# The first two weight units of the encoder block take each tile of x together, and two row blocks are prepared by halves between the tiles

## What was changed

Unit 1 joins unit 0 in `up_first`: from the second tile on each tile of `gained` meets both units (tile 0 meets unit 1 right after tile 1 has met unit 0), 4 matmuls a tile where there were 2, in four PSUM banks. `up_direct` starts with result 4. Unit 1 is loaded in two halves, as unit 0 is, and the four halves stand between the tiles of x. The row blocks are prepared in the order of `ROWS_AT`, a list of (block, chunk): blocks 0 and 5 first, chunk by chunk between the tiles, then 2, 1, 3, 4, 6. All residues of row blocks now count on one semaphore; they were all on DVE before too. On ACT the first four weight pieces are rounded behind the row factors, where they stood ahead of them.

```diff
+ROWS_AT = ((0, 0), (5, 0), (0, 1), (5, 1), (2, 0), (2, 1), (1, 0), (1, 1), (3, 0), (3, 1), (4, 0), (4, 1), (6, 0), (6, 1))
+
+TWO_ROWS = [m for m, chunk in ROWS_AT if len(ROW_SUMS[m]) > 1 and chunk == 0]
...
-            load_rows(0)
-            sp.dma_start(w_raw[:, 0, 0:PIECE], a["weights"][0][:, 0:PIECE]).then_inc(first_loaded, 16)
-            load_rows(1)
-            sp.dma_start(w_raw[:, 0, PIECE:UNIT], a["weights"][0][:, PIECE:UNIT]).then_inc(w_loaded[0], 16)
-            for k in range(2, KT):
+            for k in range(KT):
                 load_rows(k)
-            for f in range(1, F_UNITS):
+                if k < 2:
+                    sp.dma_start(w_raw[:, k, 0:PIECE], a["weights"][k][:, 0:PIECE]).then_inc(first_loaded[k], 16)
+                elif 3 <= k < 5:
+                    sp.dma_start(w_raw[:, k - 3, PIECE:UNIT],
+                                 a["weights"][k - 3][:, PIECE:UNIT]).then_inc(w_loaded[k - 3], 16)
+            for f in range(2, F_UNITS):
...
-                pe.wait_ge(first_loaded, 16)
+                def meet(s, k):
+                    if k == 0:
+                        pe.wait_ge(first_loaded[s], 16)
+                    elif k == KT // 2:
+                        f_raw_wait(pe, s)
+                    for half in range(2):
+                        mm = nc.tensor.matmul(bank(2 * s + half)[:, 0:HN], w_raw[:, s, k * P:(k + 1) * P],
+                                              gained[:, k, half * HN:(half + 1) * HN], start=k == 0, stop=k == KT - 1)
+                    return mm
...
                 for k in range(KT):
...
                     pe.wait_ge(gained_done[k // (KT // 2)], k % (KT // 2) + 1)
...
+                    mm = meet(0, k)
+                    if k == KT - 1:
+                        mm.then_inc(direct_done, 2)
+                    if k == 1:
+                        meet(1, 0)
+                    if k >= 1:
+                        mm = meet(1, k)
                 mm.then_inc(direct_done, 2)
...
-            for n in range(2, len(DIRECT)):
+            for n in range(4, len(DIRECT)):
                 up_direct(n)
...
             first_squares(0)
-            round_rows_1(0)
+            round_rows_1(4)
             first_squares(1)
             first_squares(2)
...
             first_squares(3)
-            round_rows_1(1)
             round_rows_1(2)
-            round_rows_1(3)
             row_deviation()
             load_table(ACT.Silu)
-            round_pieces(4)
             round_rows_1(4)
             act.wait_ge(rstd_spread, 1)
             copy(rstd1[:], ps[:, 6 * BANK:6 * BANK + LOC], rstd_done)
+            round_pieces(4)
+            round_rows_1(2)
...
             gate_silu(0, 1)
             round_pieces(F_CUT)
-            round_rows_1(5)
+            round_rows_1(2)
             gate_silu(0, 0)
...
-            for k in range(5):
-                gain_rows(k)
-            own_row_lo(0)
+            gain_rows(0)
+            gain_rows(1)
+            sum_rows(5, range(1))
+            own_row_lo(1)
+            gain_rows(2)
+            own_row_lo(1)
+            gain_rows(3)
+            sum_rows(5, range(1, 2))
+            gain_rows(4)
+            own_row_lo(1)
             gain_rows(5)
+            own_row_lo(1)
             add_first_squares(1)
             gain_rows(6)
             gain_rows(7)
             add_first_squares(2)
-            sum_rows(1)
-            sum_rows(3)
             add_first_squares(3)
             end_first_squares()
-            own_row_lo(1)
+            own_row_lo(2)
+            sum_rows(1)
+            first_factors()
+            sum_rows(3)
             own_row_lo(2)
             make_sums(2)
-            first_factors()
             sum_rows(4)
-            own_row_lo(3)
+            own_row_lo(2)
             dve.wait_ge(rstd_done, 1)
             for n in range(4):
                 take_direct(n)
-            own_row_lo(4)
+            own_row_lo(2)
             make_sums(6)
-            sum_rows(5)
             take_direct(4)
             take_direct(5)
             sum_rows(6)
-            own_row_lo(5)
             take_direct(6)
             take_direct(7)
...
                     if (g, i) == (1, 1):
-                        own_row_lo(6)
+                        own_row_lo(2)
```

More of the change, by code:

```diff
@@ L538, in row_lo_wait @@
         def row_lo_wait(engine, m, chunk):
-            mine = [n for n in range(STRASSEN) if (n in ROW_LO_VECTOR) == (m in ROW_LO_VECTOR)]
-            engine.wait_ge(s_lo_dve if m in ROW_LO_VECTOR else s_lo_pool, 2 * mine.index(m) + chunk + 1)
+            engine.wait_ge(s_lo_done, ROWS_AT.index((m, chunk)) + 1)
         def whole_rows(m, chunk):
@@ L549, in whole_rows @@
             return t[:, 2 * chunk:2 * chunk + 2, :]
[L551 to L556, removed]
         def cut_piece(pool, p):
@@ L734, in up_first @@
             def up_first():
-                pe.wait_ge(first_loaded, 16)
+                def meet(s, k):
[7 more added lines that the diff above has]
+                    return mm
                 for k in range(KT):
-                    if k == KT // 2:
-                        f_raw_wait(pe, 0)
                     pe.wait_ge(gained_done[k // (KT // 2)], k % (KT // 2) + 1)
-                    for half in range(2):
-                        mm = nc.tensor.matmul(bank(half)[:, 0:HN], w_raw[:, 0, k * P:(k + 1) * P],
-                                              gained[:, k, half * HN:(half + 1) * HN], start=k == 0, stop=k == KT - 1)
+                    mm = meet(0, k)
[5 more added lines that the diff above has]
+                        mm = meet(1, k)
                 mm.then_inc(direct_done, 2)
@@ L1246, in begin_results, with round_rows_1 @@
                 e.then_inc(first_done, 1)
-            def round_rows_1(m):
-                for chunk in range(2):
+            rows_rounded = [0]
+            def round_rows_1(count):
+                for m, chunk in ROWS_AT[rows_rounded[0]:rows_rounded[0] + count]:
                     if m in TWO_ROWS:
@@ L1634, in make_sums, with sum_rows @@
                 sums_made[0] = max(sums_made[0], min(n, len(ALL_PIECES)))
-            def sum_rows(m):
+            def sum_rows(m, chunks=range(2)):
                 first, op, second = ROW_SUMS[m]
@@ L1642, in sum_rows @@
                     row_lo_wait(dve, TWO_ROWS[i - 3], 1)
-                for c in range(2):
+                for c in chunks:
                     s = slice(2 * c, 2 * c + 2)
@@ L1690, in hidden_product, with own_row_lo @@
                                         ALU.mult).then_inc(prod_done, 1)
-            def own_row_lo(m):
-                for chunk in range(2):
-                    cut_rows(nc.vector, dve, m, chunk, s_lo_dve)
+            rows_cut = [0]
+            def own_row_lo(count):
+                for m, chunk in ROWS_AT[rows_cut[0]:rows_cut[0] + count]:
+                    rows_cut[0] += 1
+                    dve.wait_ge(s_hi_done, rows_cut[0])
+                    s = slice(2 * chunk, 2 * chunk + 2)
+                    cut(s_lo[:, m, s, :], whole_rows(m, chunk), s_hi[:, m, s, :], s_lo_done)
             def gain_rows(k):
```

14 lines of the change are left out of this document (3 added, 11 removed).

## The program it belongs to

```python
x = x + 0.5 * swiglu_ffn(rms_norm(x, ffn1_norm[l]), ffn1_w_up[l], ffn1_w_down[l])

def rms_norm(x, g):
    y = xf * lax.rsqrt(jnp.mean(xf * xf, axis=-1, keepdims=True) + EPS)
    return (y * g.astype(jnp.float32)).astype(x.dtype)

def swiglu_ffn(h, w_up, w_down):
    a, b = jnp.split(h @ w_up, 2, axis=-1)
    return (jax.nn.silu(a) * b) @ w_down
```

## Where the time went without the edit

| what | us |
|---|---|
| median of 3 runs | 765.29 (765.23 to 766.53) |
| the profiled execution, its own time | 764.93 |
| its span on the slowest core (core 3) | 763.1 |
| spans of the 8 cores | 761.3 to 763.1 |
| PE busy on core 3 | 749.7 (98%) |
| DVE busy | 641.2 (84%) |
| ACT busy | 397.1 (52%) |
| POOL busy | 320.7 (42%) |

### One profiled run, no edit

One profiled execution on the slowest core, in us unless ns is written; L12 is line 12 of the kernel. 1 busy time (PEld: TensorE's weight loads), 2 busy tenths in 40 slices (PEclk: granted clock), 3 DMA queues, 4 the chain that ended last, 5 costly groups with the idle time before them and its releaser, 6 DMA issues.

```text
span 763.1 us, 11868 instructions; the slowest of 8 cores (761.3 to 763.1 us)
## 1 busy us (share of the span) xinstructions
PE 749.7 (98%) x4414; PEld 680.4 (89%) x4414; DVE 641.2 (84%) x885; ACT 397.1 (52%) x631; POOL 320.7 (42%) x220
## 2 busy tenths in 40 slices
PE   7999999999999999999999999999999999999996
PEld 5789999999999999999999998999877677678885
DVE  4889999988989898989896788799567898799996
ACT  3644464434444444343434354651456677688885
POOL 0348897877686868686868500100001210000000
PEclk9999999999999999999999999999999999999999
DMA  8357140404040404030413295693039978899992
GB/s 255 108 149 223 43 154 14 166 1 166 2 149 18 143 25 138 29 138 30 133 34 119 75 260 200 227 308 134 27 104 315 305 269 296 288 314 325 323 317 87
DMA packets 41697, 122.29 MB, mean 160 GB/s; under 512 B 3880, under 2 KB 4008, under 8 KB 41384
## 3 DMA queue, kind: packets, MB, share of 16 engines
q1 hardware_dynamic: 38304, 111.95, 45.2%
q10 hardware_dynamic: 3336, 9.59, 4.1%
HBM read 121.00 MB, written 3.15 MB: 163 GB/s over the span
## 4 chain that ended last, share of the span: by engine, by line
PE 76%; DVE 11%; issue 3%; POOL 3%; DMA 3%; ACT 3%; SPq 0%; DVEq 0%; ACTq 0%
PE ps L674 23%; PE ps L676 23%; PE ps L675 23%; DVE w_lo L497 3%; POOL f_lo L561 2%; PE ps L861 2%; PE ps L730 2%; ACT w_hi L1169 1%; DMA x<-x_in 1%; DMA bias<-bias_rows 1%; PE ps L1099 1%; DVE s_lo L555 1%; DMA w_raw<-weights 1%; DVE sums_b L1632 1%; DVE probs L1889 1%
## 5 line engine op out<-in xcount | busy, mean ns | idle before, releaser
L674 PE MATMUL ps<-s_hi,f_hi 128*128 128x320 f32 x560 | 173.0, 309 | 0.0
L676 PE MATMUL ps<-s_hi,f_lo 128*128 128x320 f32 x560 | 172.8, 309 | 0.0
L675 PE MATMUL ps<-s_lo,f_hi 128*128 128x320 f32 x560 | 172.8, 309 | 0.0
L561 POOL TENSOR_TENSOR f_lo<-w_raw,f_hi 128x512 fp32r<-128x512 f32 x84 | 122.4, 1470 | 22.2 <-ACT f_hi L1178 22.2
L674 PE MATMUL ps<-hid_hi,f_hi 128*128 128x320 f32 x352 | 109.5, 311 | 0.2 <-DVE up_value L1665 0.2
L676 PE MATMUL ps<-hid_hi,f_lo 128*128 128x320 f32 x352 | 108.6, 309 | 0.0
L675 PE MATMUL ps<-hid_lo,f_hi 128*128 128x320 f32 x352 | 108.6, 309 | 0.0
L674 PEld LDWEIGHTS ps<-s_hi,f_hi 128*128 128x128 f32 x560 | 105.1, 188 | 0.1
L675 PEld LDWEIGHTS ps<-s_lo,f_hi 128*128 128x128 f32 x560 | 105.1, 188 | 0.1
L676 PEld LDWEIGHTS ps<-s_hi,f_lo 128*128 128x128 f32 x560 | 105.1, 188 | 0.0
L497 DVE TENSOR_TENSOR w_lo<-w_raw,w_hi 128x1024 fp32r<-128x1024 f32 x75 | 94.0, 1272 | 6.6 <-ACT w_hi L1169 5.3
(11 more groups left out here) (231 smaller groups left out, 1536.9 us busy)
## 6 DMA issues: line engine op xcount, KB each, us to landing
w_raw<-weights SPq DMA_DIRECT2D x153, 512.0 KB, 6.7
w_wide<-weights SPq DMA_DIRECT2D x54, 512.0 KB, 9.9
x<-x_in SPq DMA_DIRECT2D x8, 320.0 KB, 8.8
bias_rows<-rel_ext ACTq DMA_DIRECT2D x1, 2560.0 KB
bias<-bias_rows ACTq DMA_DIRECT2D x8, 320.0 KB, 7.8
gates<-b_gate ACTq DMA_DIRECT2D x1, 1536.0 KB, 13.3
mem_tok<-mem_in ACTq DMA_DIRECT2D x1, 1024.0 KB, 7.0
w_raw<-weights SPq DMA_DIRECT2D x2, 256.0 KB, 5.3
```

The costliest lines, as they stand in the source:

```text
L561: nc.gpsimd.tensor_tensor(f_lo[:, f_slot(p), :], whole_piece(p)[0], f_hi[:, f_slot(p), :].bitcast(F32), ALU.subtract).then_inc(f_lo_done, 1)
L674: nc.tensor.matmul(dst, sh, mh, start=start, stop=False)
L675: nc.tensor.matmul(dst, sh, ml, start=False, stop=False)
L676: return nc.tensor.matmul(dst, sl, mh, start=False, stop=stop)
```

## Measured

Run time stayed within half a per cent, down by 0.17%.

The changed kernel takes 764.17 us (median of the 15 executions compared) against 765.49 of the kernel before: ratio 0.9983, 95% interval 0.9976 to 0.999, so some 1.3 us faster. A second series (e5) gave 0.999 (0.998 to 1.0), an interval that just reaches no change. The forecast was 762.8 in a range of 761.8 to 765.2: the direction came, with half the size, and the time lies above the 763.8 that the prediction had named as its sign of being wrong.

What follows compares the result with a forecast made beforehand. The start was taken as bound by loads of x, with DVE up to the hidden product second. Slowest core 763.1 to 760.5 (-2.6), profiled 764.93 to 762.3, plus 0.36 for the median and 0.1 for small waits: 762.8, range 761.8 to 765.2.

Steps and rivals of the forecast that it cites:

- PE's part: Unit 1's 32 passes fill PE's waits for tiles; PE reaches row totals at 24.6 (core 3) and 25.65 (core 4).
- rival (d): Unit 1's first half lands late and PE stands some tenths on core 3; counted inside the forecast's 0.66.
- The shift to the end: A shift of the row totals carries to the end: core 3 3.3 us earlier, core 4 2.0.
- Tiles and squares: No tile late for PE; DVE and ACT end the last add of squares at 24.7, core 3 waiting some 0.2.
- Rival (a): Row totals wait for the squares, whose chain ends at 27.1; slowest core gains 1.0, time 764.3; chance 0.13.
- DVE up to the hidden product: Second bound: 22.8 us of work as before, from 24.7 to 47.5, so DVE keeps up with PE's shift.
- Rival (c): DVE and POOL block each other from 33 to 46 us; slower beyond 5.2 us paid by DVE, up to 770.0; chance 0.09.
- ACT: Roundings of blocks 0 and 5 (0.72 each) lie in waits for tiles; weight pieces start about 32, none wanted before 44.0.
- rival (b): Gain absorbed later: loads or POOL's pieces of groups 1 and 2 set the pace and PE waits; 765.3; chance 0.12.
- The sum: Core 3 ends at 759.8, core 4 at 760.5; the slowest core goes from 763.1 to 760.5, -2.6.

Runs made afterwards that it cites:

- e5: The changed kernel run once more with no edit; ratio 0.999 (0.998 to 1.0) to the kernel before.
- e11: Changed kernel with row totals and spread factors in the middle of results 4 and 5 and mem_in and rel_ext loaded early; die mean 761.02.
- e9: Changed kernel with the mem_in and rel_ext loads put behind the first silu on ACT; die mean 759.86, kernel before 762.11.
- e12: e11 with block 6's two residues on POOL in place of DVE; die mean 762.38.
- e1: Changed kernel with row totals and spread factors in the middle of results 4 and 5; die mean 761.46, kernel before 761.91.
- e2: Changed kernel with the sums of row blocks 1 and 3 put back between the squares; die mean 761.73.
- e8: e6 with four quarter units loaded and tile 0 meeting both units before tile 1; die mean 761.83.
- e10: e6 with DVE's two residues of block 6 left out (that part of the sum wrong); die mean 761.87, e6 761.98.
- e6: The same kernel as e1, run again: row totals and spread factors in the middle of results 4 and 5; ratio 1.0002 to the changed kernel.
- e3: Kernel before with only the changed loads and up_first; cores 0 and 1 take 765.4 and 766.9 (762.6 and 762.8 before).
- e7: Changed kernel with the residues of blocks 0 and 5 moved behind the last add of squares on DVE; ratio 1.002.

## Afterwards

### Why the prediction was right in direction and too large

- **PE's part**: the mechanism was right. No hole is left behind tile 1 on any core, and unit 1's first half is late on none (rival (d)). The size of the start was off: core 3 was expected at its row totals at 24.8 and came at 25.83, since it now had the hole at tile 1 that the earlier trace rows showed on core 4. In the trace of before, DVE's gain of tile 1 started at 8.1 to 8.9 us on six of the eight cores and at 7.33 on core 3; the forecast took one core's luck as its place.
- **The shift to the end**: that core 3 still ended at the predicted 759.8 is luck. Its row totals moved by 2.25 us and its end by 3.3; the other 1.1 come from PE's waits for `w_lo` and `stat` behind 500 us, which fell from 2.4 to 1.3 on this core. Over the cores of both kernels these waits lie between 1.2 and 3.1. In the mean of eight cores the row totals moved by 2.04 and the end by 1.68.
- **Tiles and squares**: the tiles were in time for PE. The chain of squares ran from tile 5 on as forecast, but tile 5's gain started at 14.9 to 16.5 us over the eight cores, where the forecast had the tile at 15.5 (16.4 on core 3, 16.2 on core 0). On core 3 the last add ended at 25.8 in place of 24.7, and PE, itself late, lost nothing by it; on core 0, where PE was early, the wait was 1.44 in place of 0.2. The term that was wrong is the price of such a wait: it costs itself and, mostly, another 1.7 through the clock. Rival (a) holds, on one core of eight here (a second waits 0.28) and two of eight in e5. Core 0, not core 4, set 761.8. Without it core 2 would have, with 761.4: it waited 0.85 for x and 1.1 for `stat` at 602 us.
- **DVE up to the hidden product**: the step that took 22.8 us over from before, because the instructions are as many, failed. From the last add to the end of the hidden product DVE worked 24.6 us without a wait, since the slowed pairs lose 4.5 beside POOL and had lost 2.6. The prediction had seen 1.2 of these. Rival (c)'s mechanism is there: the hidden product starts up to 3.65 us behind the first sum product, where the forecast made that 47.5 - 1.55 - 44.0 = 1.95. PE doesn't wait for it yet. It does at 4.6 (e11), so the point from which (c) costs something is 1.7 to 2.7 us over the forecast, not the 5.2 that the prediction put.
- **ACT**: this step failed outright. Its list was followed for the roundings and not for the two loads behind them, which stand in the sum at nothing, unnamed, although the move of block 6's rounding ahead of them is part of the change. They went out 3.6 us later, into the weights of group 2, and the wait for x at 80 us is theirs: on cores 0 to 3, none of the 12 traces with the loads early has it (e9, e11, e12), and 15 of the 32 with the change's place for them do (the change, e1, e2, e5 to e8, e10). It stays when DVE is relieved (one core of four in e10, as in e6). This is rival (b), a loss later, by a transfer that the prediction didn't name.
- **The sum**: of 2.6, 1.3 was measured. By the prediction's own measure, which asks for less than 763.8, that is no change, to which it gave 0.20; only the narrower interval of 15 executions shows the direction. Moving the two loads gave the four cores 2.3 in all against the kernel before, near what was forecast. Of its 1.1 to 1.5 over the change, PE's waits at 80 us explain 0.3 (the profile after, mean of these four cores) to 0.8 (e5). The rest is open.

### What to carry to other kernels

When an instruction moves on an engine's list, look for the loads that the same queue issues behind it: they move too, and may land where other loads are. A head start is worth what the narrowest follower leaves of it, so find each follower's lag and the point from which it bites, on every core: the time is that of the slowest, and a chain without cover is late on one of eight. Work moved to an idle engine is not free where that engine and its neighbour hold each other up.

### What the runs showed of the hardware

A wait of about one microsecond in front of the short matmuls of the row totals can halve the granted clock behind it. Seven waits of 0.90 to 2.84 us (after, e2, e5 and core 1 of e3) were followed by 6.17 to 6.59 us for the 16 passes of result 4, and the stretches on core 0 after show 0.73, 0.50, 0.91; waits of 0.28 (after), 0.82 (e7) and 0.85 (e2) left them at 4.55. One wait of 1.64 (e9, core 0) also left 4.55 with a granted clock of 1.00 throughout, so the length of the wait alone doesn't decide; what does stayed open.

A pair of DVE instructions with two inputs in SBUF (128x640, 1.55 us alone) took 3.2 to 3.5 us beside POOL's subtractions in the change and in e12. Moving 1.55 us of such work from DVE to POOL cost DVE 1.96 (e12).
